# x and the k/v weights in one pair of chunks and two blocks of three, in place of four pairs

**Profile.** The page is one execution under the profiler, slowest core; times in us unless marked ns, Lnnn a source line. Parts: engine busy times, 40 slices in busy tenths (PEclk is TensorE's granted clock), DMA queues, the critical chain, the costliest instruction groups (busy, mean ns, idle before and its releaser), DMA issues.

```text
span 278.6 us, 3566 instructions; the slowest of 8 cores (276.7 to 278.6 us)
## 1 busy us (share of the span) xinstructions
PE 269.1 (97%) x1376; PEld 223.5 (80%) x1376; DVE 168.8 (61%) x236; ACT 142.7 (51%) x246; POOL 17.4 (6%) x40
## 2 busy tenths in 40 slices
PE   6899999999999999999999999999999999999992
PEld 5898778888888888888888888888888888888881
DVE  0984978698995765565456555664556199510213
ACT  3984478778636865544455345543554296310000
POOL 2002000133041100000000000000000000000101
PEclk9799999999999999999999999999999999999997
DMA  6998999751536463573644836647266755600022
GB/s 175 309 334 285 341 325 318 281 177 49 188 116 200 162 242 105 198 237 143 226 144 159 272 112 219 173 165 265 91 215 228 258 191 186 193 0 0 2 75 75
DMA packets 15712, 51.77 MB, mean 186 GB/s; under 512 B 2128, under 2 KB 2256, under 8 KB 15696
## 3 DMA queue, kind: packets, MB, share of 16 engines
q1 hardware_dynamic: 15696, 51.55, 55.8%
HBM read 50.50 MB, written 1.05 MB: 185 GB/s over the span
## 4 chain that ended last, share of the span: by engine, by line
PE 90%; DVE 3%; DMA 2%; issue 1%; POOL 1%; ACT 1%; DVEq 0%; POOLq 0%; SPq 0%; ACTq 0%
PE V L899 11%; PE V L901 11%; PE V L900 11%; PE S L899 10%; PE S L901 10%; PE S L900 10%; PE Z L899 7%; PE Z L901 7%; PE Z L900 7%; DMA w_raw<-kv_weights 2%; DVE ropeB L631 1%; PE KH L1074 1%; DVE ropeA L625 1%; PE T L1074 1%; PE T L979 1%
## 5 line engine op out<-in xcount | busy, mean ns | idle before, releaser
L618 DVE TENSOR_TENSOR w_lo<-w_raw,w_hi 128x1024 fp32r<-128x1024 f32 x77 | 90.9, 1219 | 14.4 <-ACT w_hi L366 14.4
L366 ACT ACTIVATE w_hi<-w_raw 128x1024 fp32r<-128x1024 f32 x77 | 77.5, 1055 | 7.7 <-DMA w_raw<-weights 7.7
L899 PE MATMUL S<-w_hi,h2T_hi 128*128 128x512 f32 x96 | 38.0, 396 | 0.0
L901 PE MATMUL S<-w_hi,h2T_lo 128*128 128x512 f32 x96 | 37.5, 390 | 0.0
L900 PE MATMUL S<-w_lo,h2T_hi 128*128 128x512 f32 x96 | 37.4, 390 | 0.0
L899 PE MATMUL V<-w_hi,h2T_hi 128*128 128x512 f32 x80 | 31.7, 396 | 0.0
L901 PE MATMUL V<-w_hi,h2T_lo 128*128 128x512 f32 x80 | 31.2, 390 | 0.0
L900 PE MATMUL V<-w_lo,h2T_hi 128*128 128x512 f32 x80 | 31.1, 389 | 0.0
L899 PEld LDWEIGHTS S<-w_hi,h2T_hi 128*128 128x128 f32 x96 | 18.0, 188 | 4.0 <-issue 0.3
L471 ACT ACTIVATE sil<-S,rstdy 128x256 f32<-128x256 f32 x12 | 5.6, 474 | 30.3 <-PE S L901 30.3
L901 PEld LDWEIGHTS S<-w_hi,h2T_lo 128*128 128x128 f32 x96 | 18.0, 188 | 3.8
(11 more groups left out here) (209 smaller groups left out, 475.1 us busy)
## 6 DMA issues: line engine op xcount, KB each, us to landing
w_raw<-weights SPq DMA_DIRECT2D x86, 512.0 KB, 5.9
w_raw<-kv_weights SPq DMA_DIRECT2D x4, 256.0 KB, 6.9
xtok<-x_tok SPq DMA_DIRECT2D x2, 512.0 KB, 14.4
out<-y SPq DMA_DIRECT2D x4, 256.0 KB, 2.1
xrest<-x_rest SPq DMA_DIRECT2D x3, 320.0 KB, 6.9
postm<-post_mix SPq DMA_DIRECT2D x1, 512.0 KB, 14.8
postf<-post_ffn SPq DMA_DIRECT2D x1, 512.0 KB, 16.8
xfirst<-x_first SPq DMA_DIRECT2D x1, 332.0 KB, 3.0
```

What stands on the lines that cost most here:

```text
L366: ins = e.activation(w_hi[s][:, :], w_raw[s][:, :], ACT.Copy)
L618: e.tensor_tensor(w_lo[s][:, :], w_raw[s][:, :], w_hi[s][:, :].bitcast(F32), ALU.subtract).then_inc(w_split, 1)
L899: e.matmul(out_ap, lhi, rhi, start=start, stop=False)
L901: return e.matmul(out_ap, llo, rhi, start=False, stop=stop)
```

**Starting point.**

| | before |
|---|---|
| time, median of 2 runs | 280.13 us (279.91 to 280.35) |
| the profiled execution's own time | 280.61 us |
| its span, slowest core (core 5) | 278.6 us |
| spans of all cores | 276.7 to 278.6 us |
| PE busy | 269.1 us, 97% |
| DVE, ACT busy | 168.8 us, 142.7 us |
| HBM read | 50.50 MB |

**Task.**

```python
h = rms_norm(x, norm_mix_pre[l])
z = h @ w_in[l]                       # 1024 -> q 512 | k 128 | v 128 | sgu u 512 | sgu v 512
k = apply_rope(z[..., o1:o2].reshape(B, S, KV_HEADS, HEAD_DIM), cos, sin)
v = z[..., o2:o3].reshape(B, S, KV_HEADS, HEAD_DIM)
...
x = x + rms_norm(mix, norm_mix_post[l])
f = swiglu(rms_norm(x, norm_ffn_pre[l]), w_gate[l], w_up[l], w_down[l])
x = x + rms_norm(f, norm_ffn_post[l])
```

**Change tried.** The first pair of chunks keeps its x transfer (with the gains) and gets its weights in two transfers of one chunk each, in rows of 1 KB for a partition, under one semaphore. Chunks 2 to 4 and 5 to 7 come as blocks: x in rows of 3.75 KB (before 2.5 KB), weights in rows of 3 KB (before 2 KB). The third chunk of a block's weights and the two of the first pair share the two slots: columns 0 to 767 of a slot hold a block, the last 256 one chunk of the first pair. On ScalarE and VectorE the squares and sums of chunks 2 and 3 move behind the conversions of chunk 4, and the conversion of x's chunk 6 ahead of that of the weights' chunk 5. The slots are given back after chunks 4 and 7 (before: 3 and 7).

```diff
--- before.py
+++ after.py
@@ -56,7 +56,7 @@
 X_OF = [slice(CH, CH + P), slice(CH + P, CH + 2 * P), slice(0, P)]
 
 
-def build_kernel(nc, weights, kv_weights, x_first, x_rest, x_tok, post_mix, post_ffn, sinks, ln_g, ln_b, sgu_wt, sgu_bt,
+def build_kernel(nc, weights, kv_first, kv_weights, x_first, x_rest, x_tok, post_mix, post_ffn, sinks, ln_g, ln_b, sgu_wt, sgu_bt,
                  rope, halo_bias, out):
     KB = 1024
     START = 1152
@@ -78,7 +78,7 @@
     actT_hi, actT_lo = at("actT_hi", 140, [KF, TOK], F32R), at("actT_lo", 162, [KF, TOK], F32R)
 
     xfirst = at("xfirst", 128, [NGAIN + 2 * XW])
-    xrest = [at(f"xrest{i}", 140 + 2.5 * i, [2 * XW]) for i in range(KD // 2 - 1)]
+    xrest = [at(f"xrest{i}", 140 + 3.75 * i, [3 * XW]) for i in range(2)]
     mixT_hi = [at(f"mixT_hi{t}", 140 + 4 * t, [D], F32R) for t in range(TILES)]
     mixT_lo = [at(f"mixT_lo{t}", 148 + 4 * t, [D], F32R) for t in range(TILES)]
     gv, tn, vn, gu, sB = ([at(f"{n}{t}", kb + 2 * t, [SW]) for t in range(TILES)]
@@ -183,19 +183,26 @@
     def chunk(c):
         return slice(c * P, (c + 1) * P)
 
+    def block_of(k):
+        return (k + 1) // 3
+
+    def kv_place(k):
+
+        return (k, 3 * P * 2) if k < 2 else ((k - 2) // 3, (k - 2) % 3 * 2 * P)
+
+    def kv_cols(k):
+        return slice(kv_place(k)[1], kv_place(k)[1] + 2 * P)
+
     def xT(k):
         if k < 2:
             return xfirst[:, NGAIN + k * XW:NGAIN + (k + 1) * XW]
-        return xrest[k // 2 - 1][:, k % 2 * XW:(k % 2 + 1) * XW]
+        return xrest[block_of(k) - 1][:, (k - 2) % 3 * XW:((k - 2) % 3 + 1) * XW]
 
     def gain(i):
         return xfirst[:, i:i + 1]
 
     def half(a):
         return slice(a * HALF, (a + 1) * HALF)
-
-    def quarter(a):
-        return slice(a * 2 * KVW, (a + 1) * 2 * KVW)
 
     def slot(p):
         return p % RING
@@ -229,8 +236,10 @@
                 e.dma_start(w_raw[slot(p)][:, :], weights[p - Q0, :, :]).then_inc(w_in[slot(p)], 16)
 
             def load_kv(h):
-                w = half(h % 2)
-                e.dma_start(w_raw[h // 2][:, w], kv_weights[h, :, :]).then_inc(kv_in[h], 16)
+                if h < 2:
+                    e.dma_start(w_raw[h][:, kv_cols(h)], kv_first[h, :, :]).then_inc(kv_in[0], 16)
+                else:
+                    e.dma_start(w_raw[h - 2][:, 0:6 * P], kv_weights[h - 2, :, :]).then_inc(kv_in[h - 1], 16)
 
             def load_x(i):
                 if i:
@@ -238,9 +247,13 @@
                 else:
                     e.dma_start(xfirst[:, :], x_first).then_inc(xT_in[0], 16)
 
-            for h in range(4):
-                load_x(h)
-                load_kv(h)
+            load_x(0)
+            load_kv(0)
+            load_kv(1)
+            load_x(1)
+            load_kv(2)
+            load_x(2)
+            load_kv(3)
             for p in range(Q0, V0):
                 load_piece(p)
             e.dma_start(cs[:, :, :], rope).then_inc(cs_in, 16)
@@ -339,13 +352,13 @@
         @block.scalar
         def _(e):
             def x_hi(k):
-                e.wait_ge(xT_in[k // 2], 16)
+                e.wait_ge(xT_in[block_of(k)], 16)
                 e.activation(hx_hi[:, k, :], xT(k), ACT.Copy, scale=gain(k)).then_inc(x_hi_done, 1)
 
             def kv_hi(k):
-                w = quarter(k % 4)
-                e.wait_ge(kv_in[k // 2], 16)
-                e.activation(w_hi[k // 4][:, w], w_raw[k // 4][:, w], ACT.Copy).then_inc(kv_hi_done, 1)
+                s, w = kv_place(k)[0], kv_cols(k)
+                e.wait_ge(kv_in[block_of(k)], 16 if k > 1 else 32)
+                e.activation(w_hi[s][:, w], w_raw[s][:, w], ACT.Copy).then_inc(kv_hi_done, 1)
 
             def q_first_hi():
                 e.wait_ge(*loaded(Q0))
@@ -491,15 +504,15 @@
             square_x(1)
             x_hi(2)
             x_hi(3)
-            square_x(2)
             kv_hi(2)
             kv_hi(3)
-            square_x(3)
             x_hi(4)
             kv_hi(4)
+            square_x(2)
+            square_x(3)
             x_hi(5)
+            x_hi(6)
             kv_hi(5)
-            x_hi(6)
             x_hi(7)
             kv_hi(6)
             kv_hi(7)
@@ -601,7 +614,7 @@
                                 ALU.subtract).then_inc(w_split, 1)
 
             def kv_lo(k):
-                w, s = quarter(k % 4), k // 4
+                s, w = kv_place(k)[0], kv_cols(k)
                 e.wait_ge(kv_hi_done, k + 1)
                 e.tensor_tensor(w_lo[s][:, w], w_raw[s][:, w], w_hi[s][:, w].bitcast(F32),
                                 ALU.subtract).then_inc(kv_split, 1)
@@ -797,16 +810,16 @@
             x_lo(3)
             kv_lo(2)
             kv_lo(3)
-            add_x(2)
             x_lo(4)
             kv_lo(4)
+            add_x(2)
+            add_x(3)
             x_lo(5)
+            x_lo(6)
             kv_lo(5)
-            x_lo(6)
             x_lo(7)
             kv_lo(6)
             kv_lo(7)
-            add_x(3)
             add_x(4)
             q_first_lo()
             q_second_lo()
@@ -912,6 +925,8 @@
                 per = PIECE // n
                 p, w = p0 + k // per, slice(k % per * n, (k % per + 1) * n)
                 if p0 == 0:
+                    p, w = kv_place(k)[0], kv_cols(k)
+                if p0 == 0:
                     e.wait_ge(x_split, k + 1)
                     e.wait_ge(kv_split, k + 1)
                 elif p == Q0 and k == 0:
@@ -924,7 +939,7 @@
                                 k == 0, k == KD - 1)
                     if k == KD - 1:
                         ins.then_inc(z_done, 1)
-                if last and k % per == per - 1:
+                if last and (k in (4, 7) if p0 == 0 else k % per == per - 1):
                     piece_used(p, ins)
 
             def turn_k():
@@ -1199,7 +1214,8 @@
     angles = rope_table()
     shared = {
         "weights": np.concatenate([pieces(w) for w in streamed[1:]]),
-        "kv_weights": streamed[0].reshape(4, 2, P, 2 * KVW).transpose(0, 2, 1, 3).reshape(4, P, 4 * KVW),
+        "kv_first": streamed[0][:2 * P].reshape(2, P, 2 * KVW),
+        "kv_weights": streamed[0][2 * P:].reshape(2, 3, P, 2 * KVW).transpose(0, 2, 1, 3).reshape(2, P, 6 * KVW),
         "post_mix": bcast(norm_mix_post), "post_ffn": bcast(norm_ffn_post),
         "sinks": bcast(attn_sinks), "ln_g": bcast(sgu_ln_g), "ln_b": bcast(sgu_ln_b),
         "sgu_wt": np.asarray(sgu_w)[0].transpose(2, 0, 1), "sgu_bt": np.asarray(sgu_b)[0].T,
@@ -1211,11 +1227,12 @@
         first = c * TOK
         own = before[first:first + XW]
         turn = np.concatenate([np.zeros((CH, 96), np.float32), angles])[first:first + XW]
-        pairs = own.T.reshape(KD // 2, 2, P, XW).transpose(0, 2, 1, 3).reshape(KD // 2, P, 2 * XW)
+        chunks = own.T.reshape(KD, P, XW)
+        first_pair = chunks[:2].transpose(1, 0, 2).reshape(P, 2 * XW)
         tiles = [slice(CH, CH + P), slice(CH + P, CH + 2 * P), slice(0, P)]
         in_maps.append(shared | {
-            "x_first": np.ascontiguousarray(np.concatenate([gains, pairs[0]], axis=1)),
-            "x_rest": np.ascontiguousarray(pairs[1:]),
+            "x_first": np.ascontiguousarray(np.concatenate([gains, first_pair], axis=1)),
+            "x_rest": np.ascontiguousarray(chunks[2:].reshape(2, 3, P, XW).transpose(0, 2, 1, 3).reshape(2, P, 3 * XW)),
             "x_tok": np.ascontiguousarray(np.stack([own[s] for s in tiles])),
             "rope": np.ascontiguousarray(np.stack([turn[s] for s in tiles], axis=1)),
             "halo_bias": np.full((P, 1), NEG if c == 0 else 0.0, np.float32),
```

**Outcome.** New time over old: 1.0079, so slower.

| | before | after |
|---|---|---|
| time, median | 280.06 us (10 executions) | 282.32 us (11 executions) |
| ratio | | 1.0079, 95% interval 1.0066 to 1.0093 |
| span of the slowest core in the profiled execution | 278.6 us (core 5) | 279.7 us (core 6) |
| spans of all cores | 276.7 to 278.6 us | 278.5 to 279.7 us |
| start of chunk 2 on TensorE, median of 8 cores | 9.59 us | 11.12 us |

The account below looks back on a forecast made before the run. Arrival of x and k/v weights bounds the kernel to about 17 us, then TensorE. Tail 1.1 us less rate 0.7 us: 0.4 us later on cores like core 2, slowest core little changed; forecast 280.2 us, range 278.7 to 281.8.

Parts of the forecast that it names:

- the slowest core: Core setting the reported time: already late, its chunks 6 and 7 there in time, so it changes by little either way.
- the split's 0 to 0.5 us: First pair's weights, on the slowest core's chain: two transfers issued some 0.47 us apart, 0 to 0.5 us of loss.
- The tail: Behind the last x landing, as on core 2: three chunks hang on the last block, about 1.1 us more.
- The rate term: Transfers of x and k/v weights: longer rows move faster, half of a 1.5 us difference counted, 0.7 us gained.
- The rival that came true in part: the clock: First pair lands later, TensorE idles behind its warm-up, more cores at 1.2 GHz: 1.5 to 2 us more, 282 us.

**Why the prediction was wrong.**

The prediction was no measurable change, 280.2 us with a range up to 281.8; measured were 282.32 us against 280.06 us, a ratio of 1.0079.

**The main cause.** The chunks that TensorE waits for became ready later, and the k/v projection ended later: chunk 2 started at 11.12 us in place of 9.59 us, chunk 5 at 14.66 us in place of 13.00 us, and the first q product came at 17.94 us in place of 16.67 us (medians of the 8 cores; chunk 2 was later on all eight, q on seven). Two parts of the change make this delay, in about equal halves. With only the split of the first pair's weights into two transfers, q began 0.5 us later than before and the ratio was 1.0039 (1.0025 to 1.0053). With only the blocks of three and the new order, and the first pair's weights whole, it was 0.7 us and 1.0050 (1.0033 to 1.0067). On top of this common delay the slowest core loses time to its clock, as told below.

**The steps that failed.** The prediction took two things as given that did not hold: that longer rows bring the last landing 0.7 us forward, and that the slowest core, being late already, keeps its time. It also left out the wait ahead of chunk 2, and put the split's 0 to 0.5 us aside as a matter of the slowest core.

**The sum, term by term.** For a core that waits for the last landing the prediction counted 1.1 us for a tail that is one chunk longer, less 0.7 us for a higher rate of longer rows, so 0.4 us. The tail was about right: from the landing of the last weights to the first q product the median core took 4.54 us in place of 3.65 us, 0.9 us more. The rate term had the wrong sign: the last weights landed at 13.45 us in place of 12.83 us, 0.6 us later and not 0.7 us earlier. With only the blocks of three and the new order they landed at 12.58 us, 0.25 us earlier. And such a core was not the typical one: before, the chain of waits went through the last transfer of x on two of the eight cores.

**The wait that was left out.** The prediction saw only the last landing, though before the change TensorE already waited 0.45 to 1.67 us ahead of chunk 2 on six of the eight cores. Chunk 2 now needs 864 KB behind the first pair, before 576 KB. Six chunks of 1.08 us from 11.12 us end at 17.60 us, 0.9 us behind the old end of 16.67 us, so this wait alone would have made the kernel slower. The tail that the prediction named lies just behind it: chunk 5 was ready so late that q came at 17.94 us. On three cores the last block's weights came last there; on five VectorE did, still busy with what the new order of the conversions puts ahead of them. That order was not run apart from the blocks. With the first block cut into chunk 2 alone and chunks 3 and 4, chunk 2 started at 9.32 us, but then TensorE waited ahead of chunk 5, up to 1.41 us on one core, and q began at 17.79 us, 0.15 us earlier. So taking away the first wait alone gains almost nothing.

**The step that failed for the metric: the slowest core.** The prediction held that the slowest core was late already and would change by little. Of that core it was true in the profiled executions: core 5 has 278.6 us in both. But it was the slowest only in that execution, in which its clock fell to half from 9.13 to 12.54 us: in 20 executions of the kernel before on two other chips, six different cores were the slowest. The median core moved by 1.2 us, so that nothing was left of core 5's distance, and in the profile after the slowest is core 6 with 279.7 us, which fell to half clock while it had work.

**The term that was not there: a higher rate.** The 0.7 us of gain was half of the difference between 274 GB/s early in the kernel and 331 GB/s later, read as a matter of row length. Core 2 moved 274 GB/s from 4.5 to 10.4 us before, and after:

```profile
4.50:10.40 5.90, 4.01 (x25) 3.78 (x23) 3.03 (x7) 3.29 (x9) 0.00 (x0) 0.79 0.92 283
```

The last number of the line is the GB/s, 283. That core gained a little, but over all eight cores the median went from 268 to 263 GB/s, and with the blocks alone to 267: rows of 3 to 3.75 KB moved no faster than those of 2 to 2.5 KB. From the other side, reading the first pair's weights in rows of 1 KB under one issue took 1.0006 (0.9981 to 1.0031) of the time before. So the length of these rows did not set the rate of that stretch, and reading 274 against 331 GB/s as a matter of rows was wrong; what does set it was not isolated. The Trainium skill, "DMA: Bandwidth & Descriptors", section "Specifications", puts the smallest transfer for line rate at 512 B; the run with rows of 1 KB agrees, with its 1.0006.

**The term that was too small: the split.** The prediction allowed 0 to 0.5 us for the second transfer of the first pair; alone it moved the first q product by 0.5 us, the top of that range, on the median core, and cost 0.39% of the time, 1.1 us. The row size is not the reason, as the run with 1 KB rows under one issue shows. A second issue stands in the queue and moves every issue behind it by some 0.47 us: on one core the x transfer that chunk 2 needs was issued at 2.11 us instead of 1.63 us, and the busy share of the DMA engines in the first 8 us went from 0.74 to 0.675 (medians of the cores). The later issue can account for some 0.5 us of the 1.0 us by which chunk 2 came later with the split alone; whether the rest comes from the smaller size of the two transfers was not isolated.

**The rival that came true in part: the clock.** As the way to a slower kernel the prediction named a first pair that lands later, a longer wait behind the warm-up and a fall of the granted clock to half on more cores, at 282 us. It is there, beside the delay; that the 282 us came out is in part luck, since the common delay of 1.3 us was not in them. In the profiled execution four cores of eight fell to 0.50 (the 1.2 GHz level) in the first 20 us, one before. A fall lasts 3.4 us and so costs up to 1.7 us, and only where TensorE has work in that time. The three falls behind the warm-up cost little, since these cores then waited less for the first block; the slowest core fell behind the wait ahead of chunk 2, just after that chunk had started, and reached q at 19.12 us when the median was 17.94. Over the 12 executions with core spans on record, 34 of 96 spans had a mean clock of 0.9925 or less, with a median of 279.9 us against 278.5 us for the others; in 10 of the 12 executions the slowest core was one of them. For the kernel before, on two other chips, it was 6 of 160; on one of these two it was 3 of 80 before, 11 of 48 with the split alone and 11 of 32 with the blocks alone, so the chip is not the reason.

Since the metric is the slowest core, some 0.9 us of the 2.2 us is left for this when the common delay of 1.3 us is taken off; that is a remainder, and not a measurement of its own. The run with the first block cut points to more: q came nearly as late there, only 6 of 80 core spans had a low mean clock, and the ratio was 1.0020 (1.0003 to 1.0038), 0.6 us, so that by that reading some 1.6 us would fall to the clock. The share of the clock stays open between these two. The Trainium skill, "TensorE: Matmul & The Clock Gate", section "Part 1: The HAM clock gate", has two states for the clock that this gate lets through, 1.2 and 2.4 GHz; the trace agrees, every full slice of 1 us within a fall reads 0.50.

That the longer waits bring the falls is likely: in the profiles of the eight kernels measured here, 25 of the 64 cores had a wait of TensorE as long as the 1.78 us ahead of the one fall before, or longer, and 14 of these fell, against 1 of the other 39. It is not shown by a change of the wait alone: with ten transposes added in TensorE's waits three cores of eight still fell (ratio 1.0057, 1.0039 to 1.0076), but waits of up to 2.7 us were left.

**What was right.** Matmul work and the stages behind the k/v projection did not change, and a shift of the end of this projection is a shift of the kernel's end: the median first q product moved by 1.3 us and the median span of a core, in the profiled executions, by 1.2 us.

**What to carry to other kernels.**

In a stage that consumes chunks as they land, check the wait at the front of every block, and not only the one behind the last landing: joining chunks delays the first of each block to the landing of its last, even when no byte is added. See on how many cores a path is the one that ends last before pricing it: here the last landing was it on two of eight. Ahead of the first needed chunk, count issues on the queue, not only bytes: one more moved everything behind it by 0.47 us, while shorter rows under the same issue cost nothing measurable here. And do not take the slowest core of one execution for the slowest core: one that is late by a fall of its clock hides a common delay only in that execution, and only as long as that delay stays below its distance.

**What was not expected of the hardware.**

- The first 256 KB of weights in two transfers cost 0.39% of the whole kernel (two of 1 KB rows) and 0.78% (two over 64 partitions each, where the two issues took 1.17 us in place of 0.90 us), though no byte was added.
- Of two cores that started the same chunk within 0.03 us of each other, one kept its clock and one fell to half for 3.4 us, with the same work ahead of them and an idle time of 2.32 and 2.41 us behind them: the same program loses up to 1.7 us on some cores and nothing on others.
